# ScalarE's two later weight splits of a small-expert unit, each moved one step earlier

## The diff under test

In the small form, ScalarE's split of the down part 3U+4 moves from behind the Silu (and the occasional `sums_out` and `next_sent_out`) to ahead of it, and the split of part 3U+5, the next unit's first gate and up part, moves from behind the high half of the product to ahead of it. The orders on VectorE, TensorE and the DMA queue stay as they are, and so do all waits and buffers.

```diff
                     act.wait_ge(x_used.h, i * RING + pair_of(U))
                     act.activation(both_halves, pair_bank(U), ACT.Copy).then_inc(zc.h, 1)
                     split(3 * U + 3, i)
+                    split(3 * U + 4, i)
                     act.wait_ge(ht.h, i * 2 + (U + 1))
                     act.activation(gated[:, U % 2, :], turn_bank(U)[:, 0:P], ACT.Silu).then_inc(si.h, 1)
                     if U % n_units == 0 and times == 1:
                         sums_out(U // n_units - 1)
                     if U % n_units == 5 and times == 1:
                         next_sent_out(U // n_units)
-                    split(3 * U + 4, i)
+                    split(3 * U + 5, i)
                     act.wait_ge(hp.h, i * 2 + (U + 1))
                     act.activation(small_halves[:, U % 2, :, 0, :], v3(small_hid[:, U % 2, :], 2), ACT.Copy).then_inc(hh.h, 1)
-                    split(3 * U + 5, i)
```

## The program it belongs to

```python
D_MODEL, SEQ, N_EXPERTS, TOP_K, D_FF_EXPERT = 1024, 256, 8, 2, 3584

def _swiglu(h, w_gate, w_up, w_down):
    return (jax.nn.silu(h @ w_gate) * (h @ w_up)) @ w_down

def _moe_swiglu(h, router, w_gate, w_up, w_down):
    ...
    def expert_block(args):
        x_blk, e = args
        return _swiglu(x_blk, w_gate[e], w_up[e], w_down[e])

    yb = lax.map(expert_block, (xb, block_e)).reshape(-1, d)
    y = jnp.zeros_like(xt).at[s_tok].add(yb[dest] * s_gate[:, None].astype(xt.dtype))
    return y.reshape(shp)
```

## The kernel as it stood

| what | value |
|---|---|
| median of 3 runs | 2827.96 us (2824.19 to 2833.26) |
| profiled execution | 2817.92 us, span 2816.1 us |
| busy share of the span | PE 92%, VectorE 68%, ScalarE 52% |
| ScalarE weight splits L2935, all experts | 336, mean 1919 ns, from 1211.5 to 2181.2 us |
| VectorE weight splits L3047, all experts | 336, mean 2289 ns |
| 1720 to 2180 us, about the small experts | DMA share 0.95 and 369 GB/s; VectorE busy 402.80 us, ScalarE 350.90 us, PE 385.16 us |
| the same stretch, ScalarE's Silu L2964 waits for the fold L2817 | 109.7 us in 55 waits |
| the same stretch, TensorE's down L2839 waits for VectorE's low half L3085 | 66.6 us in 50 waits |
| the same stretch, ScalarE's splits L2935 wait for a weight load | 0.3 us in 1 wait |
| the pair product's first part in one unit, 8 matmuls L2790 | from 1968.71 us to the next part's first at 1970.62 us |

### One profiled run, no edit

One profiled execution on the slowest core, in us unless ns is written; L12 is line 12 of the kernel. 1 busy time (PEld: TensorE's weight loads), 2 busy tenths in 40 slices (PEclk: granted clock), 3 DMA queues, 4 the chain that ended last, 5 costly groups with the idle time before them and its releaser, 6 DMA issues.

```text
span 2816.1 us, 50149 instructions
## 1 busy us (share of the span) xinstructions
PE 2599.1 (92%) x20966; PEld 2191.2 (78%) x20966; DVE 1913.9 (68%) x2321; ACT 1478.4 (52%) x1809; POOL 112.9 (4%) x82
## 2 busy tenths in 40 slices
PE   7998898999999978889999998888888899989999
PEld 5874876888777768778888887666666789988999
DVE  4455875322444667578898988889888667666766
ACT  4354243222333542467777777878777455454544
POOL 1100000000013000011000000000000000000000
PEclk9997999999999999989999999999999999999999
DMA  9424001322225240089999999999999435542453
GB/s 374 187 81 194 35 3 60 112 98 91 103 89 197 75 173 4 2 313 356 346 370 342 363 348 346 384 354 401 353 372 364 158 116 184 191 154 105 165 181 119
DMA packets 81948, 581.78 MB, mean 207 GB/s; under 512 B 9288, under 2 KB 11088, under 8 KB 11856
## 3 DMA queue, kind: packets, MB, share of 16 engines
q1 hardware_dynamic: 78480, 571.48, 53.7%
q10 hardware_dynamic: 3264, 7.33, 0.8%
HBM read 577.73 MB, written 1.05 MB: 206 GB/s over the span
## 4 chain that ended last, share of the span: by engine, by line
PE 74%; DVE 12%; ACT 6%; issue 4%; PEld 1%; DMA 1%; PEldq 0%; POOL 0%; POOLq 0%; SPq 0%; ACTq 0%; DVEq 0%
PE banks L2796 11%; PE banks L2839 10%; PE banks L3255 9%; PE banks L1262 9%; PE banks L1042 8%; ACT arena_split L2935 4%; PE banks L1288 4%; PE banks L1076 4%; PE banks L1719 3%; DVE ring_split L3047 3%; PE banks L3619 2%; PE banks L2817 2%; PE banks L2282 1%; PEld banks L862 1%; DVE ring_split L314 1%
## 5 line engine op out<-in xcount | busy, mean ns | idle before, releaser
L3047 DVE TENSOR_TENSOR ring_split<-ring,arena_split 128x2048 fp32r<-128x2048 f32 x336 | 764.4, 2289 | 109.9 <-ACT arena_split L2935 106.2
L2935 ACT ACTIVATE arena_split<-ring 128x2048 fp32r<-128x2048 f32 x336 | 644.6, 1919 | 30.6 <-PE banks L2839 25.0
L314 DVE TENSOR_TENSOR ring_split<-ring,arena_split 128x2048 fp32r<-128x2048 f32 x139 | 321.4, 2313 | 308.9 <-ACT arena_split L308 308.9
L2839 PE MATMUL banks<-arena_split 128*128 128x512 f32 x672 | 247.6, 409 | 78.2 <-DVE arena_split L3085 69.0
L308 ACT ACTIVATE arena_split<-ring 128x2048 fp32r<-128x2048 f32 x141 | 268.9, 1908 | 87.8 <-PE banks L1262 74.0
L2839 PEld LDWEIGHTS banks<-arena_split 128*128 128x128 f32 x672 | 128.9, 192 | 130.2 <-issue 39.6
L1042 PE MATMUL banks<-mix_split,ring_split 128*128 128x256 f32 x704 | 199.1, 283 | 0.0
L1042 PE MATMUL banks<-h_split,arena_split 128*128 128x256 f32 x704 | 197.6, 281 | 0.0
L1042 PE MATMUL banks<-mix_split,arena_split 128*128 128x256 f32 x704 | 196.6, 279 | 0.2
L2839 PE MATMUL banks<-ring_split,arena_split 128*128 128x512 f32 x448 | 183.1, 409 | 0.0
L2790 PE MATMUL banks<-arena_split 128*128 128x512 f32 x448 | 179.4, 400 | 0.0
(11 more groups left out here) (472 smaller groups left out, 5659.5 us busy)
## 6 DMA issues: line engine op xcount, KB each, us to landing
ring<-parts SPq DMA_DIRECT2D x539, 1024.0 KB, 5.2
arena<-bias ACTq DMA_DIRECT2D x2, 2048.0 KB, 9.0
x_buf<-xt SPq DMA_DIRECT2D x2, 1024.0 KB, 6.5
arena<-parts SPq DMA_DIRECT2D x2, 1024.0 KB, 17.3
constants<-con SPq DMA_DIRECT2D x1, 1824.0 KB, 15.4
out<-x_buf ACTq DMA_DIRECT2D x4, 256.0 KB, 2.2
arena<-lora ACTq DMA_DIRECT2D x2, 256.0 KB, 5.1
arena<-gate ACTq DMA_DIRECT2D x2, 256.0 KB, 5.3
```

Of the source, the lines that this page charges most:

```text
L314: dve.tensor_tensor(low_slots[:, n % RING, :], slots[:, n % RING, :], high[:, m % high.shape[1], :].bitcast(F32), ALU.subtract).then_inc(w ...
L2839: mm = pe.matmul(bank(4 + half), h, w[:, j, half * 512:(half + 1) * 512], start=times == 1 and u == 0 and j == 0 and g == 0, stop=u == n_u ...
L2935: act.activation(high[:, m % 3, :], slots[:, m % RING, :], ACT.Copy).then_inc(wh_ok.h, 1)
L3047: dve.tensor_tensor(low_slots[:, m % RING, :], slots[:, m % RING, :], high[:, m % 3, :].bitcast(F32), ALU.subtract).then_inc(wl_ok.h, 1)
```

## A guess before measuring

It took a chain over the engines, then the weight loads, as the bound. 12 us from plain units plus about 1 us in each of 16 add units made 28 us, cut to 14 us: 2814 us, range 2800 to 2828 us.

## Measured

Faster: a run takes 1.1% less time than it did.

The changed kernel takes 2790.11 us in the median of 4 runs (2787.79 to 2793.73), against 2826.07 us (2819.56 to 2833.26) of the kernel before on the same chip. The ratio is 0.9888 with a 95% interval of 0.9864 to 0.9911, so about 32 us are gone by the ratio; the two medians lie 36 us apart. The profiled execution has a span of 2788.5 us, 27.6 us less than before.

A forecast was written before the change was run, and what follows sets the result against it.

The forecast's parts named there:

- the chain: Small unit: low half, down product, fold, Silu, ScalarE's and VectorE's down-part splits, next low half; 7.77 us, no engine full.
- new link: Next part's split waits for the pair product, ahead of the product's high half; chain 7.5 us, 0.3 us under 7.77.
- the cap by the loads: Small-expert stretch: 176 MB at 390 to 400 GB/s take 440 to 451 of 460 us, leaving 10 to 20 us.
- raw sum: Saving over plain units and units with an add before the loads were counted: 28 us together.
- units with an add: The 16 units that also add the last expert's result: about 1 us saved each, by an estimate.
- the plain units: Some 40 small-expert units without an add: 0.3 us saved each by the shorter chain, 12 us in all.
- its two terms: 12 us from some 40 plain units, and about 1 us from each of 16 units with an add.

## Afterwards

### Why the prediction was right about the side and wrong about the size

**Main cause.** The gain of 32 us (ratio 0.9888) comes from one move: ScalarE's split of the down part left the chain that runs from one unit's low half of the product to the next. With that move alone the kernel took 2786.8 us; with the other move alone it took 2821.3 us, the same as before. In the profiled executions the stage of the small experts became 30.4 us shorter. By an estimate from its intervals, 15.8 us of that are the shorter chain in the sixteen units that also add the last expert's result, 11.3 us are a clock of TensorE that now falls in three of these units where it fell in ten, and 3.3 us come from all other units.

**Right: the chain.** The prediction read the chain low half, down product, fold, Silu, ScalarE's split, VectorE's split, low half, at 7.77 us in the unit it looked at, and said that the split fits under ScalarE's wait for the fold. That wait fell from 109.7 us to 0.6 us. It also named a new link (the next part's split waits for the pair product and now stands ahead of the product's high half) and put the new chain at 7.5 us. With only half of each part loaded, so that no load disturbs, the plain unit takes 7.36 us, and in a unit of that run VectorE waits 0.26 us for that high half. That this link alone sets the 7.36 us is not shown: with the down part's split moved alone, which leaves the link out, most plain units take about 7.44 us, as they do with both moves.

**Wrong, and the step that put the forecast outside: the cap by the loads.** The prediction cut a raw sum of 28 us to 10 to 20 us, because 176 MB at 390 to 400 GB/s take 440 to 451 us of the 460 us that the stretch had. The bytes do not belong to that stretch. Its own row, 369 GB/s over 460 us, is 170 MB; the other six parts of 1 MB, as many as the ring holds, lie outside it, and after 2180 us nothing more is loaded (1 GB/s over 10 us). By an estimate, 170 MB at 390 to 400 GB/s take 425 to 436 us, which leaves 24 to 35 us, room for the whole raw sum. The rate was right as a mean, 395 GB/s over 430 us of the changed kernel, but it was no limit: the changed kernel moved 419 GB/s over 60 us, and the kernel before had moved 418 GB/s over six plain units in a row while ScalarE's splits waited for loads for 0.3 us in the whole stretch. Nor were the 336 GB/s in the scatter stretch a limit. They came with the slow chain; in the same 60 us the changed kernel has 398. Without the cap the forecast would have been 28 us, a ratio of 0.990, inside the measured 0.9864 to 0.9911.

The Trainium skill ("HBM Reference", Specifications (TRN2)) puts one core that streams alone at about 425 GB/s; the 419 GB/s of this trace lie close to it.

**Wrong in size: units with an add were put at about 1 us saved each, 16 us in all.** They gave 27.1 us (159.0 to 131.9 us over sixteen intervals from one low half to the next). At a steady clock 1 us was right: 8.95 us went to 7.96 us, where VectorE is busy for 7.92 of 8.00 us and sets the pace. But ten of the sixteen took about 10.54 us before, all with a mean granted clock of 0.84. In one of them TensorE had waited 1.88 us for VectorE; in the unit ahead of it the granted clock fell to 0.52 over scatter and fold, about 1.2 of 2.4 GHz, inside the chain. 1.59 us in ten intervals is 15.9 us. The changed kernel gets 11.3 us of it back, because three of its sixteen intervals still have a fallen clock (9.45 to 9.49 us at 0.82, against 7.90 us in the fourth of their kind). The cause is shown by an experiment: seven more matmuls in that wait, on the kernel before, kept the clock at 1.00, brought all sixteen intervals to about 8.96 us and made the kernel faster by 0.48% (0.34 to 0.61%). The windows of the profile held a sign of this before the change: PEclk 0.94 and 336 GB/s in the stretch with the scatters, 0.97 and 400 in the next; the prediction read the two columns on its right and not this one.

The Trainium skill ("TensorE: Matmul & The Clock Gate", What's actually happening) says that the clock gate knows two levels, 1.2 and 2.4 GHz, and that recent activity of TensorE decides between them. The trace agrees: the same matmul starts every 0.43 or every 0.24 us, with a granted clock of 0.52 and 1.00 over such stretches.

**Wrong in size: the plain units were put at 12 us.** The 39 other intervals gave 3.3 us. A typical one fell by 0.22 us (7.65 to 7.43), somewhat less than the 0.3 us expected; the unit of 7.77 us that the prediction started from was longer than most. The loads do hold here: ScalarE waits for them for 25.2 us, single units take up to 8.80 us, and halving the loads gives 5.9 us back over these 39 intervals. In the last interval of three experts the change even costs 0.54 us (8.75 to about 9.29 us), because the split now stands ahead of the Silu, which in one of them starts 4.61 us after the low half, against 3.42 us before. So the loads took about 6 us in these units; they did not cut the sum as a whole. The raw 28 us stand near the 30.4 us that the stage gained, yet its two terms were off by +11 and -9 us: that the total is near is luck.

**Not needed: the second move.** With it the stage takes 430.8 us, without it 427.3 us. The difference lies in the add intervals (131.9 and 127.8 us), where the clock fell in three with it and in one without it. One profile of each kernel does not show that the move causes this. The whole times, 2790.1 and 2786.8 us, are too close to call one faster.

### What to carry to other kernels

When a chain passes over several engines, look for work in it that waits for nothing in the chain and move it into the wait just ahead; in this kernel that was one 1.92 us split, and the same move of a split that was not in the chain did nothing. Before pricing such a move, read the granted clock of the stretch beside its waits: a shorter wait on TensorE can give back a slow stretch that is longer than the wait removed. And before capping a gain by the loads, count the bytes that move in the very stretch whose time is divided, and look for the highest rate that a shorter window of the trace already shows: a mean over units that wait for something else is not the limit.

### What the hardware showed that was not expected

TensorE's clock fell after waits of 1.88 us between bursts of steady work, but not after all of them. In the kernel before, the down product at 1974.48 us had waited 1.88 us and ran slow, with an interval of 10.55 us; the one at 1993.99 us had waited 1.89 us, and its interval was 8.96 us. Over the stage, 20 down products had waited 1.75 to 2.07 us, and in ten of their intervals the clock fell; in the other 35, which had waited 1.44 us or less, it never did. In the changed kernel it fell after waits of 2.48, 2.52 and 2.62 us and not after waits of 2.60, 2.17 and 2.02 us. Which of the long waits lead to a fall was not settled here.

Filling the wait with seven matmuls made the kernel faster although it did more work, and in three places moved the fall one unit further on. The granted clock also goes with the spread of one kernel's times: of 17 executions of the kernel before, the fastest (2812.95 us) had a mean granted clock of 0.979 and the slowest (2825.44 us) one of 0.972. That a different number of falls makes this spread is likely, but no run here shows it.
